# Splitting the second half of the next expert's first matrix before the block's gate, on ScalarE and VectorE

**Profile.** How to read it: one execution, slowest core, us unless ns; L and a number is a source line. 1 busy time by engine, 2 the same in 40 slices (tenths; PEclk the granted TensorE clock), 3 DMA queues, 4 the chain that set the end, 5 groups by cost and what they waited for, 6 DMA issues and landing times. The chain is left out here.

```text
span 3418.6 us, 60822 instructions
## 1 busy us (share of the span) xinstructions
PE 3047.9 (89%) x17404; PEld 2187.5 (64%) x17405; DVE 2087.6 (61%) x3378; ACT 1035.2 (30%) x1710; POOL 958.5 (28%) x1340
## 2 busy tenths in 40 slices
PE   7798999899989998929999999998999899999880
PEld 3345654565466546527888878887777777878770
DVE  1158577767866786654455565656666566566647
ACT  0022222222222222212233343344444343344421
POOL 2001112112110302042333343444443333333433
PEclk9899999999999999959999999999999999999995
DMA  8510212022102210115678788788888688787755
GB/s 302 203 72 3 88 68 74 1 88 87 56 2 100 74 56 2 50 71 171 149 211 220 205 254 228 215 227 259 253 251 243 199 230 224 205 255 213 235 133 209
DMA packets 111197, 528.46 MB, mean 155 GB/s; under 512 B 15284, under 2 KB 15412, under 8 KB 90474
## 3 DMA queue, kind: packets, MB, share of 16 engines
q1 hardware_dynamic: 52076, 330.34, 27.2%
q0 software_dynamic: 55600, 187.53, 23.7%
q10 hardware_dynamic: 3408, 9.00, 0.7%
HBM read 407.14 MB, written 119.69 MB: 154 GB/s over the span
## 5 line engine op out<-in xcount | busy, mean ns | idle before, releaser
L1485 PE MATMUL bank<-w_high,xt_high 128*128 (+1 forms) x1416 | 569.0, 402 | 45.6 <-DVE w_low L1669 43.2
L508 PE MATMUL bank<-arena 128*128 128x512 f32 x1344 | 587.5, 596 | 16.2 <-DVE arena L947 16.2
L1485 PE MATMUL bank<-w_high,xt_low 128*128 (+1 forms) x1416 | 557.0, 393 | 0.0
L1485 PE MATMUL bank<-w_low,xt_high 128*128 (+1 forms) x1416 | 555.5, 392 | 0.0
L508 PEld LDWEIGHTS bank<-arena 128*128 128x128 f32 x1344 | 253.8, 191 | 330.4 <-issue 309.5
L1669 DVE TENSOR_TENSOR w_low<-raw,w_high (+1 forms) x260 | 306.6, 1221 | 131.8 <-ACT w_high L1550 131.6
L1485 PEld LDWEIGHTS bank<-w_high,xt_high 128*128 128x128 f32 x1416 | 268.7, 190 | 104.3 <-issue 52.7
L1799 POOL DMA_INDIRECT y_acc<-yo,sidx x176 | 306.6, 1742 | 83.5 <-POOL sidx L1797 78.0
L1550 ACT ACTIVATE w_high<-raw (+1 forms) x260 | 261.1, 1053 | 163.7 <-issue 90.9
L1703 DVE TENSOR_TENSOR hm<-hm,bank 128x256 f32<-128x256 f32 x177 | 74.4, 420 | 375.4 <-ACT hm L1582 375.4
L1485 PEld LDWEIGHTS bank<-w_high,xt_low 128*128 128x128 f32 x1416 | 266.9, 188 | 56.9
(11 more groups left out here) (410 smaller groups left out, 4549.7 us busy)
## 6 DMA issues: line engine op xcount, KB each, us to landing
raw<-in_w SPq DMA_DIRECT2D x65, 2048.0 KB, 9.0
raw<-in_w SPq DMA_DIRECT2D x65, 1024.0 KB, 5.1
arena<-in_w_in SPq DMA_DIRECT2D x28, 1536.0 KB, 7.2
arena<-in_w_mod SPq DMA_DIRECT2D x12, 2048.0 KB, 8.7
arena<-in_xt SPq DMA_DIRECT2D x4, 2048.0 KB, 12.5
factors<-in_x SPq DMA_DIRECT2D x16, 512.0 KB, 13.7
u_rows<-tmp SPq DMA_DIRECT2D x16, 512.0 KB
y_acc<-tmp SPq DMA_DIRECT2D x16, 512.0 KB, 2.6
```

The source lines that it names most:

```text
L508: mm = pe.matmul(bank[n % 4][:, :], wb[g % 2][:, c, (n % GRP) * P:(n % GRP + 1) * P], ut[:, c, :], start=(c == 0), stop=(c == DC - 1))
L1485: mm = pe.matmul(bank[2 + q][:, :], xt_p[q][xp][:, k, :], w13p[wp][:, bass.ds(par * DC + k, 1), :].rearrange("p a n -> p (a n)"), start=(k ...
```

**Old kernel.**

| | before |
|---|---|
| median of 3 runs | 3413.37 us (3412.5 to 3429.76) |
| profiled execution, its own time | 3420.47 us |
| span of its profile | 3418.6 us |
| mean granted clock of TensorE | 0.954 |
| busy: PE / DVE / ACT / POOL | 89% / 61% / 30% / 28% |
| PE busy from 2400 to 2600 us | 185.99 of 200 us |
| DMA share from 2400 to 2600 us | 0.88, 259 GB/s |

**Task.**

```python
def _moe_ffn(u, w_router, e_bias, w13, w2, ws13, ws2):
    ...                                   # routing; the token list of each expert is padded to whole blocks of 128
    def body(acc, blk):
        tok, wt, e = blk
        xb = jnp.take(h_pad, tok, axis=0)                     # 128 x 1024
        gate, up = jnp.split(xb @ w13[e], 2, axis=-1)         # w13[e]: 1024 x 512
        y = (jax.nn.silu(gate) * up) @ w2[e]                  # w2[e]: 256 x 1024
        return acc.at[tok].add(y.astype(jnp.float32) * wt[:, None]), None
    ...
    sg, su = jnp.split(h @ ws13, 2, axis=-1)
    shared = (jax.nn.silu(sg) * su) @ ws2
    return (acc[:n].astype(u.dtype) + shared).reshape(bsz, s, d)
```

**Change tried.** In the step of each block, on ScalarE and on VectorE alike, the split of the last two pieces of the next expert's first matrix (`HALVES[1]`, in the blocks where the table says `SPLIT_B`) moves from behind the block's gate to ahead of it. On ScalarE the gate is the Silu of the first 256 columns, on VectorE the product with the other 256 (`times_up`). The waits of both are the same as before.

```diff
@@ scalar: def step(b, q, j)
                 next_turn(b, j, SPLIT_A, w13_loaded, h_ready, split13, HALVES[0])
+                next_turn(b, j, SPLIT_B, w13_loaded, h_ready, split13, HALVES[1])
                 gate(b, q)
-                next_turn(b, j, SPLIT_B, w13_loaded, h_ready, split13, HALVES[1])
                 copy_x(b + 2, q)
                 next_turn(b - 1, j - 1, SPLIT_B, w2_loaded, y_ready, split2)
@@ vector: def step(b, q, j)
                 next_turn(b, j, SPLIT_A, split13, HALVES[0])
+                next_turn(b, j, SPLIT_B, split13, HALVES[1])
                 times_up(b, q)
-                next_turn(b, j, SPLIT_B, split13, HALVES[1])
                 copy_x(b + 2, q)
                 dve.wait_ge(y_ready, b + 1)
                 dve.wait_ge(yo_free, b)
```

**After the run.** The kernel now needs 6.3% more time.

| | before | after |
|---|---|---|
| median | 3419.53 us (4 runs, 3412.5 to 3429.76) | 3634.55 us (4 runs, 3627.87 to 3640.77) |
| ratio after / before, 95% interval | | 1.0627 [1.0605, 1.0649] |
| span of the profile | 3418.6 us | 3628.8 us |
| mean granted clock of TensorE | 0.954 | 0.927 |

What follows compares the result with a forecast made beforehand. TensorE was taken to bound the routed experts' blocks, with 43.2 us of matrix waits and 35.3 us of row waits. Sum: 3413 - 43 + 8 = 3378 us, 8 times in 10 between 3367 and 3400 us.

Steps and rivals of the forecast that it cites:

- TensorE's 43.2 us of waits for the low part of the next first matrix: TensorE in the routed experts' blocks: 29 waits, 43.2 us, for the first matrix's low part; nearly all taken as gone.
- The gate's product, pushed back a little: VectorE's gate product: a few tenths of a microsecond later, about 2 us for the gate in one-block experts; costs little.
- a fifth of the gain, some 8 us: Matrix loads released earlier meet GpSimd's transfers: about 8 us given back, mostly as longer TensorE waits for gathered rows.
- the strongest other way: Earlier loads delay gathers and additions: 35 us more row waits, some 10 us gate waits; 3415 or 3430 us; no own chance.
- 663.8 us of GpSimd waiting for its additions: GpSimd's loop: waits 663.8 us for additions to land, 4.1 us a block, so it has little room to run faster.
- 0.6 us of room a block: GpSimd's loop: waits only 99.8 us, 0.6 us a block, for VectorE's results, read as little room to run faster.
- the rival cause: Theory B, from the experiments: VectorE's splits slow GpSimd's index and descriptor work, so gathers start late; no chance given.

**Why the prediction was wrong.**

The forecast was 3378 us, the measurement 3634.55 us against 3419.53 us before, a ratio of 1.0627 [1.0605, 1.0649]. Point by point:

- *TensorE's 43.2 us of waits for the low part of the next first matrix would go.* Right: in the trace after there is none. With the first matrices loaded to one eighth, the change even gave 61.5 us (3386.97 us down to 3325.47 us).
- *The gate's product, pushed back a little, would cost little.* Right for the change as made: TensorE has no wait for it worth a row. It would not be right for any order: with VectorE's half alone it became 117.9 us of waits and the kernel took 3604.01 us.
- *The matrix loads, released earlier, would meet GpSimd's transfers, and a fifth of the gain, some 8 us, would come back, mostly as longer waits for gathered rows.* This is the step that failed. The 8 us were a guess at a fifth and came from no transfer's time; the waits for rows grew by 153.4 us (35.3 to 188.7 us), and TensorE's busy time by 89.4 us, for which the sum had no term.
- *In the strongest other way the waits for rows would double, 35 us more, and the time be 3415 to 3430 us.* The right mechanism, sized at less than a quarter of what it cost in waits, and with nothing for the clock.

The main cause: the subtraction that ends the split also releases the load of the next raw matrix, 2 MB. Moved ahead of the gate, it comes 0.25 us behind the last subtraction of the second matrix instead of 4.6 us, and so the two loads are asked for 3.5 us apart (median) instead of 7.6 us. The load falls on the gather of the next rows. The one followed in the trace lands in 11.3 us instead of 7.1 us; TensorE needs it 7.7 us after its issue instead of 9.8 us, and waits 3.75 us. At 7.1 us it would still have been in time. Of 162 gathers 55 take over 9 us, where 7 did. With the splits left early and only the release of the load held back, the kernel took 3509.06 us at a gap of 5.9 us, and 3419.1 us (one run) at 9.2 us, so the loss goes with the load's time and not with the splits'. With these loads cut to one eighth of their bytes the waits for rows are 2.4 us, though the splits and all the rest stand as in the changed kernel.

The second part of the cost is the clock. Behind a wait of 3.75 us the products take 0.63 us instead of 0.39 us for some microseconds; over the kernel that is the 89.4 us by which TensorE's busy time grew for the same 17404 products, at a mean granted clock of 0.927 instead of 0.954. The waits of before for the low part, 1.49 us on average, cost hardly anything of the kind: the stretch from 2400 to 2600 us, with eight of them, kept a granted clock of 1.00, and the whole stage (1700 to 3325 us) had 0.99, where the one after (1700 to 3530 us) had 0.93. So 43.2 us in 29 short waits cost little more than themselves, and 188.7 us in 55 waits of 3.4 us on average cost about half as much again. The Trainium skill, page "TensorE: Matmul & The Clock Gate", section "HAM oscillation — how this bites in real kernels", describes products between waits for DMA that start each time at the lower clock; by the 0.63 us rows the trace agrees.

How to have seen it: the prediction read the waits of a whole stage as a budget (663.8 us of GpSimd waiting for its additions, 0.6 us of room a block) and put no transfer on a time line. The times of the gathers, of the loads and of the turnings stood in the trace of before: a gather issued at 2442.43, landed 7.1 us later and used 9.8 us after its issue, and a load of 2 MB asked for at 2447.13, so that the two shared only the gather's last 2.4 us. A load of 9 us that moves 4 us earlier covers nearly the whole of such a gather.

GpSimd, the rival cause, did slow down: its small index instruction takes 0.19 us alone and about 1 us beside most of VectorE's splits, and 81 of 161 took over 0.5 us after, where 38 of 162 did before. The Trainium skill, page "GPSIMD Engine Reference", section "1. Specifications", has the two engines contend where a VectorE instruction has two inputs in SBUF, as the subtraction has; the trace agrees. But GpSimd was nearly as slow in the changed kernel with small loads, which took 3325.47 us. In the one block followed, the gather was issued 0.5 us later behind the turning ahead of it, and the wait was 3.75 us. What share of the 188.7 us its slowness has over the stage when the loads are full was not separated; with the load held back behind VectorE's evictions (3419.1 us), the kernel still waited 49.4 us for rows, 14.1 us more than before, and that remainder was not explained.

**What to carry to other kernels.**

An operation that frees a buffer is also the start of the transfer that fills it: before moving it, put the transfers of the stage on one time line and see what the freed load will run beside. Small transfers with little slack, such as a gather that the next products wait for, pay most; release the large load behind them, by a semaphore of its own, instead of at the earliest time. Here this won back the loss (3419.1 us) and no more. Of two engines that hand work to each other, try the first one's half alone: here ScalarE's copies ahead of the gate, with VectorE's subtractions left in place, gave 0.7% (3391.26 us), as it shortened the wait and moved the load by only 0.9 us.

**What the runs showed of the hardware.**

- A gather of 128 rows (512 KB) took 5.1 us between two loads, 7.1 us where it met the end of one and the start of the next, and 11.3 us where a load of 2 MB was asked for at the same moment, though the two are issued by different engines. Over the stage the median went only from 5.6 to 6.2 us; the tail, 7 against 55 over 9 us, carries the cost. The Trainium skill, page "DMA: Bandwidth & Descriptors", section "Issuing engines are not separate DMA queues", says that transfers started by different engines run on the same 16 DMA engines and interleave; the 11.3 us agree.
- GpSimd's addition of 128 indices took about 0.19 us in each of the 100 cases of before in which VectorE ran no split beside it, and over 0.5 us in 38 of the 62 in which it did.
- From 2400 to 2600 us of before, TensorE kept its upper clock over waits of 1.49 us, most of them 20 us or more apart; after, it was found at the lower one behind a wait of 3.75 us. In the kernel with VectorE's half alone the waits were at most 2.6 us, and the mean granted clock was 0.937 all the same, so single long waits are not all that lowers it.
